# Root and silu tables loaded by dummy calls, norm weights multiplied beside the sum of squares, the last branch computed by columns

### What is the reference?

```python
h = rmsnorm(x, norm_mix_pre)
proj = h @ w_in
p_rwkv, p_conv, p_attn, p_gate = jnp.split(proj, IN_SPLITS, axis=-1)
y_a = rwkv7_time_mix(p_rwkv, ...)      # 512 wide
y_b = short_conv_mix(p_conv, conv_w)   # 512 wide
y_c = dilated_attention_mix(p_attn)    # 256 wide
g_a, g_b, g_c = jnp.split(jax.nn.sigmoid(p_gate), 3, axis=-1)
merged = g_a * (y_a @ wb[:512]) + g_b * (y_b @ wb[512:1024]) + g_c * (y_c @ wb[1024:])
x = x + rmsnorm(merged @ w_out, norm_mix_post)
h = rmsnorm(x, norm_ffn_pre)
gate, up = jnp.split(h @ w_ffn_in, 2, axis=-1)
x = x + rmsnorm((jax.nn.silu(gate) * up) @ w_ffn_out, norm_ffn_post)

def rmsnorm(x, g):
    return x * lax.rsqrt(jnp.mean(x * x, axis=-1, keepdims=True) + 1e-6) * g
```

### What was edited?

Branch 0's two slots hold other columns: before, each held two of the four row blocks of `w_branch` in all 1024 columns; after, each holds all four row blocks, in the columns 0 to 255 of either half for the first and 256 to 511 for the second. Each is a unit of its own in a PSUM bank of its own, with products 256 wide in place of 512, and its gating and adding follow it. The list of steps sets `m_turn` 0 and `out` 0 ahead of `m_turn` 1. On ScalarE a dummy activation on one column, of root, of silu and of root again, stands ahead of the first root, the first silu and the last root. On VectorE the first and the last norm multiply the product by the norm's weights once the squares are summed, and then, in one instruction for each 256 columns, multiply by the inverted root and add the residual.

```diff
@@ -105,7 +105,7 @@
     slots += near_values + [("pv_far", 0), ("pv_far", 1), ("pv_near",)]
     slots += gate(2) + branch(2) + gate(1) + gate(0) + branch(1)
 
-    slots += branch(0) + [("m_turn",)] + [("out", i) for i in range(4)]
+    slots += branch(0) + [("m_turn", 0), ("out", 0), ("m_turn", 1)] + [("out", i) for i in range(1, 4)]
     up = lambda m: [("up", m, i) for i in range(4 if UP_WIDTH[m] == 256 else 2)]
     slots += up(0)
     for m in range(1, UPS):
@@ -157,7 +157,7 @@
                 for i in range(KEYS // P):
                     add(None, u, "turn", spec[1], i, cost=213)
             elif kind == "m_turn":
-                for a in range(4):
+                for a in (2 * spec[1], 2 * spec[1] + 1):
                     add(None, None, "m_turn", a, cost=213)
             elif kind == "f_turn":
                 for a in range(UP_WIDTH[spec[1]] // P):
@@ -215,6 +215,11 @@
             products(u, n, kind, range(4 * spec[2], 4 * spec[2] + 4), 0, width=TAIL if kind == "tail" else OWN)
         elif kind == "pair":
             products(new_unit("own", spec[1]), n, "own", range(KT), 0, tiles=2, pitch=256)
+        elif spec[0:2] == ("branch", 0):
+            i = spec[2]
+            u = new_unit(*spec[0:2 + i])
+            for k in range(4):
+                add(n, u, "wide", kind, k, k * 512, 256, i * 256, 256, k == 3, cost=430)
         elif kind in ("gate", "branch"):
             u = new_unit(kind, spec[1]) if spec[2] == 0 else units.index((kind, spec[1]))
             for i in range(2):
@@ -905,11 +910,16 @@
 
             stream(unit_end[OUT])
 
+            def load_table(function):
+
+                s.activation(small[:, 44:45], eps, function)
+
             def root(i):
 
                 act.wait_ge(z_summed, i + 1)
                 s.activation(rstd(i), ps[:, 0, i:i + 1], ACT.Sqrt, bias=eps, scale=1.0 / D).then_inc(z_root, 1)
 
+            load_table(ACT.Sqrt)
             act.wait_ge(products_done, marks[unit_end[OUT]])
             s.activation(squares, ps[:, bank(OUT)], ACT.Square, accum_out=small[:, 40:41]).then_inc(squared_z, 1)
             root(0)
@@ -918,7 +928,9 @@
                 last = s.activation(squares[:, quarter[q]], z[:, quarter[q]], ACT.Square, accum_out=small[:, 41 + q:42 + q])
             last.then_inc(squared_z, 1)
             root(1)
+            load_table(ACT.Silu)
             stream(len(steps) + 9)
+            load_table(ACT.Sqrt)
             act.wait_ge(products_done, slot_mark(N_SLOTS - 1))
             s.activation(squares, ps[:, 4], ACT.Square, accum_out=small[:, 43:44]).then_inc(squared_z, 1)
             root(2)
@@ -1077,15 +1089,10 @@
                     dve.wait_ge(sums_read, i + 1)
                     link(v.tensor_tensor(merged[:], merged[:], term[:], ALU.add))
                 else:
-                    for q in range(2):
-                        c = quarter[q]
-                        last = v.tensor_tensor(term[:, c], src[:, c], gate[:, c], ALU.mult)
-                        if q == 1:
-                            last.then_inc(sums_read, 1)
-                            dve.wait_ge(sums_read, i + 1)
-                        else:
-                            link(last)
-                        v.tensor_tensor(merged[:, c], merged[:, c], term[:, c], ALU.add).then_inc(merged_made, 1)
+                    c = quarter[i - 2]
+                    v.tensor_tensor(term[:, c], src[:, c], gate[:, c], ALU.mult).then_inc(sums_read, 1)
+                    dve.wait_ge(sums_read, i + 1)
+                    v.tensor_tensor(merged[:, c], merged[:, c], term[:, c], ALU.add).then_inc(merged_made, 1)
 
             def gate_up(u):
                 m = units[u][1]
@@ -1241,14 +1248,16 @@
                 dve.wait_ge(rstd_made, i + 1)
 
             stream(first_of_slot[S_FFN])
-            invert(0)
             dve.wait_ge(late_loaded, 32)
+            dve.wait_ge(squared_z, 1)
             for q in range(2):
                 c = quarter[q]
-                v.scalar_tensor_tensor(out=z[:, c], in0=ps[:, bank(OUT), c], scalar=rstd(0), in1=gains[:, 0, c], op0=ALU.mult,
-                                       op1=ALU.mult).then_inc(z_read, 1)
-                dve.wait_ge(z_read, q + 1)
-                v.tensor_tensor(z[:, c], z[:, c], x_own[:, c], ALU.add).then_inc(x_added, 1)
+                v.tensor_tensor(z[:, c], ps[:, bank(OUT), c], gains[:, 0, c], ALU.mult).then_inc(z_read, 1)
+            invert(0)
+            dve.wait_ge(z_read, 2)
+            for q in range(2):
+                c = quarter[q]
+                v.scalar_tensor_tensor(out=z[:, c], in0=z[:, c], scalar=rstd(0), in1=x_own[:, c], op0=ALU.mult, op1=ALU.add).then_inc(x_added, 1)
             pre = par(C_FPRE, KT).rearrange("p (c a) -> p a c", c=2)
             for q in range(2):
                 dve.wait_ge(h_turned, q + 1)
@@ -1256,11 +1265,14 @@
                                 pre[:, 2 * q:2 * q + 2].unsqueeze(3).broadcast_to((P, 2, 2, OWN)), ALU.mult).then_inc(h_kept, 1)
             invert(1)
             stream(len(steps) + 9)
+            dve.wait_ge(squared_z, 3)
+            for q in range(2):
+                last = v.tensor_tensor(f_silu[:, q], ps[:, 4, quarter[q]], gains[:, 1, quarter[q]], ALU.mult)
+            link(last)
             invert(2)
             for q in range(2):
                 c = quarter[q]
-                link(v.scalar_tensor_tensor(out=f_tok[:, q], in0=ps[:, 4, c], scalar=rstd(2), in1=gains[:, 1, c], op0=ALU.mult, op1=ALU.mult))
-                v.tensor_tensor(z[:, c], f_tok[:, q], z[:, c], ALU.add).then_inc(out_made, 1)
+                v.scalar_tensor_tensor(out=z[:, c], in0=f_silu[:, q], scalar=rstd(2), in1=z[:, c], op0=ALU.mult, op1=ALU.add).then_inc(out_made, 1)
 
 
         @block.tensor
@@ -1628,6 +1640,9 @@
         elif kind == "gate":
             c = GATE_T * P + spec[1] * D
             part = rows(w_in[:, c:c + D], 2 * spec[2], 2 * spec[2] + 2)
+        elif spec[0:2] == ("branch", 0):
+            c = 256 * spec[2]
+            part = rows(np.concatenate([w_branch[:, c:c + 256], w_branch[:, HALF + c:HALF + c + 256]], axis=1), 0, 4)
         elif kind == "branch":
             k = 4 * spec[1] + 2 * spec[2]
             part = rows(w_branch, k, k + 2)
```

### Where does the old version spend its time?

How to read it: one execution, slowest core, us unless ns; L and a number is a source line. 1 busy time by engine, 2 the same in 40 slices (tenths; PEclk the granted TensorE clock), 3 DMA queues, 4 the chain that set the end, 5 groups by cost and what they waited for, 6 DMA issues and landing times.

```text
span 383.3 us, 8852 instructions; the slowest of 8 cores (371.2 to 383.3 us)
## 1 busy us (share of the span) xinstructions
PE 332.4 (87%) x3647; PEld 191.3 (50%) x3647; DVE 145.0 (38%) x334; ACT 117.6 (31%) x245; POOL 3.7 (1%) x11
## 2 busy tenths in 40 slices
PE   0998899999989979988999885898987789999962
PEld 0443434344778867977888563544322233333320
DVE  1517373434446623764046751465062020000001
ACT  2312766574730243112362041111331212000002
POOL 1000000000010000000000000000000000000000
PEclk9999888888888888888799997999998969999998
DMA  7999630303269144038578639999999999999980
GB/s 187 320 341 351 236 112 0 109 0 106 62 230 302 57 156 168 3 137 271 178 212 239 184 108 294 333 344 336 340 339 337 345 352 319 345 343 333 347 325 27
DMA packets 13159, 87.45 MB, mean 228 GB/s; under 512 B 1600, under 2 KB 1856, under 8 KB 3136
## 3 DMA queue, kind: packets, MB, share of 16 engines
q1 hardware_dynamic: 12672, 85.31, 67.2%
q0 software_dynamic: 448, 1.57, 1.3%
HBM read 86.62 MB, written 0.26 MB: 227 GB/s over the span
## 4 chain that ended last, share of the span: by engine, by line
PE 61%; DVE 11%; DMA 10%; issue 6%; ACT 6%; SPq 3%; DVEq 0%; ACTq 0%
PE ps L1305 20%; PE ps L1323 11%; DMA w_raw<-weights 10%; PE ps L1316 4%; SPq L614 3%; PE ps L1521 3%; PE ps L1361 2%; PE ps L1498 2%; PE ps L1352 2%; PE ps L1377 2%; DVE tt L1173 1%; PE ps L1488 1%; PE ps L1553 1%; PE ps L1546 1%; PE ps L1328 1%
## 5 line engine op out<-in xcount | busy, mean ns | idle before, releaser
L1305 PE MATMUL ps<-xn,w_raw 128*128 128x512 f32 x112 | 59.2, 692 | 1.8 <-DVE xn L965 1.8
L1305 PEld LDWEIGHTS ps<-xn,w_raw 128*128 128x128 f32 x112 | 24.2, 219 | 35.9 <-issue 35.9
L1305 PE MATMUL ps<-xg,w_raw 128*128 128x512 f32 x32 | 17.3, 696 | 10.0 <-DMA w_raw<-weights 10.0
L1096 DVE SCALAR_TENSOR_TENSOR f_tok<-ps,small,f_silu 128x256 f32<-128x256 f32 (+1 forms) x6 | 2.8, 462 | 55.1 <-ACT f_silu L787 55.1
L1316 PE MATMUL ps<-xs_own,w_raw 128*64 128x68 f32 (+1 forms) x576 | 23.6, 248 | 0.0
L1316 PEld LDWEIGHTS ps<-xs_own,w_raw 128*64 128x64 f32 x576 | 21.7, 159 | 1.2 <-issue 0.6
L1173 DVE TENSOR_TENSOR tt<-tt,ps 64x128 f32<-64x128 f32 (+1 forms) x48 | 13.8, 287 | 14.5 <-PE ps L1521 14.0
L1323 PE MATMUL ps<-w_raw,h_t 128*64 128x512 f32 x72 | 17.9, 634 | 0.2 <-DVE h_t L1255 0.2
L1305 PEld LDWEIGHTS ps<-xg,w_raw 128*128 128x128 f32 x32 | 7.1, 225 | 19.1 <-issue 19.1
L1193 DVE TENSOR_TENSOR state<-state,ps 128x256 f32<-128x256 f32 x7 | 2.9, 421 | 33.7 <-PE ps L1553 33.7
L1135 DVE TENSOR_TENSOR mt<-ps,consts 128x256 f32<-128x256 f32 x16 | 6.2, 421 | 23.8 <-PE ps L1501 12.0
(11 more groups left out here) (264 smaller groups left out, 532.1 us busy)
## 6 DMA issues: line engine op xcount, KB each, us to landing
w_raw<-weights SPq DMA_DIRECT2D x43, 1024.0 KB, 17.4
w_raw_rwkv<-weights SPq DMA_DIRECT2D x12, 1024.0 KB, 17.0
w_raw_xn<-weights SPq DMA_DIRECT2D x6, 1024.0 KB, 18.8
w_raw_att<-weights SPq DMA_DIRECT2D x5, 1024.0 KB, 20.6
w_raw_mix<-weights SPq DMA_DIRECT2D x4, 1024.0 KB, 11.6
x_win<-x_window SPq DMA_DIRECT2D x4, 512.0 KB, 10.9
w_raw<-x_tok SPq DMA_DIRECT2D x2, 1024.0 KB, 10.7
w_raw_score<-weights SPq DMA_DIRECT2D x2, 1024.0 KB, 20.6
```

Of the source, the lines that this page charges most:

```text
L1305: ins = t_.matmul(ps[:, bank(u), 0:many], w[:, c:c + P], given, start=(k == 0), stop=(k == KT - 1))
```

### How fast was the old version?

| | before |
|---|---|
| time, median of 3 | 381.33 us (379.37 to 385.28) |
| time of the profiled execution | 384.84 us |
| its span (slowest of 8 cores; all 371.2 to 383.3) | 383.3 us |
| TensorE busy | 332.4 us (87%) |
| VectorE busy | 145.0 us (38%) |
| ScalarE busy | 117.6 us (31%) |
| granted TensorE clock, median of cores 0 to 3 and of 4 to 7 | 0.953 and 0.895 |
| moved by DMA | 87.45 MB, mean 228 GB/s over the span |
| the same from 225 us to the end | 49.48 MB, mean 311 GB/s |

### What was predicted before the run?

From about 230 us the weight stream bounds the kernel; only the last norm is bound by its own ScalarE and VectorE chain. 1.28 + 0.9 - 0.1 = 2.1 us, with the middle 2.4 us, gives 378.9 us, range 376.2 to 381.3.

### Did it help?

The kernel now needs 0.74% less time.

Over 17 runs each, taken in turn, the changed kernel took 379.31 us as a median (377.11 to 396.67) and the kernel before 385.28 us (379.37 to 394.09). Runs in which one half of the chip ran at a lower clock are among these and are left out of the comparison; without them the ratio is 0.9926 with a 95% interval of 0.9899 to 0.9953, which on 381.33 us is 2.8 us less (1.8 to 3.9). The profiled execution took 377.57 us; its slowest core, core 6, spanned 375.9 us.

The account below looks back on a forecast made before the run.

Parts of the forecast that it names:

- the table load moved ahead: Last norm: the 1.28 us table load moves ahead of the last product's end, gaining 1.28 us.
- two passes instead of four behind the root: Last norm: two pairs of a 0.48 and a 0.43 us pass become two passes of 0.48 us, 0.9 us less.
- the multiplications by the weights: Last norm: two multiplications run beside the small product and the root, and may delay the reciprocal by 0.1 us.
- The middle: Around branch 0 and the output product: TensorE saves 4 to 5 us but waits for the last slot; counted 0 to 0.5 us.
- the stream slow as the engines crowd closer together: Weight stream from 230 us on: 2.8% off its rate costs 4.0 us against 2.1 us won, giving 383.2 us.
- the first wait: TensorE, 293.97 to 296.50 us, after branch 0: 2.5 us, of which computing by columns should hide some 2 us.
- The second wait: TensorE, 303.54 to 310.34 us, after the output product: 6.8 us, cut some 2.2 us by table load and two VectorE passes.
- within 2%: Whole kernel: time within 2% of before, chance 0.91; faster by over 2% 0.06, slower by over 2% 0.03.

### Why was the prediction right in its mechanism and missed in sizes?

**The main cause.** The changed kernel is 2.8 us faster (ratio 0.9926, 0.9899 to 0.9953), and the traces put 2.1 to 2.2 us of it on the last norm, which follows the last slot of weights. From the last product's end to the end of the span it took 7.2 us before and 5.1 us after. With only the last norm changed, the kernel was 2.0 us faster (ratio 0.9949, 0.9899 to 0.9999).

**Its parts held, near enough.** The prediction counted 1.28 us for the table load moved ahead, 0.9 us for two passes instead of four behind the root, and 0.1 us lost to the multiplications by the weights. From the start of the small product to the end of the root it took 1.92 us before and 0.64 us after: 1.28 us. From the root's end to the reciprocal's start it took 0.10 us before and 0.25 us after, because VectorE was still multiplying: 0.15 us lost. From the reciprocal's start to the end of the last sum it took 2.21 us before and 1.15 us after: 1.06 us, not 0.9, since the four passes took 1.94 us with the gaps between them, which the prediction left out (their own times add up to 1.82), and the two new ones follow each other so closely that they take 0.88 us and not 0.96. The sum is 2.19 us, where the prediction had 2.1.

The Trainium skill, "ScalarE: Activation LUTs", section "What ACT_TABLE_LOAD costs", states about 1.28 us for the load and about 1.38 us more to drain, 2.66 us for every switch of table set. The trace agrees with the load, 1.28 us, but not with the rest: taking this switch off the path shortened it by 1.28 us, with ScalarE empty when the load began.

**The middle was worth nothing that the runs can tell, as forecast, and the reason is shown.** The prediction held that the time saved around branch 0 and the output norm would be spent waiting for weights, and gave it 0 to 0.5 us. With all of the change but the last norm, TensorE began the feed-forward 12.9 to 13.2 us after branch 0 on every core, instead of 16.4 us or more, and the ratio was 1.002 (0.9976 to 1.0065); in the feed-forward its cores then waited 6.8 to 10.9 us for weights, against 2.2 to 5.9 us in the kernel before (9.6 and 3.2 us on the slowest core of each). With half the bytes loaded from the output product on and the same work for TensorE, it never waited for a slot there, and the changed kernel was 8 us (5 to 11) faster than the kernel before under the same loads, or 6.5 us by the means, of which its stages explain 5.4 us. So the saving is real, and the stream hides it. Nor did the stream slow as the engines crowd closer together, which was the prediction's way to a slower kernel: from 310 to 360 us it moved 332 to 340 GB/s on the eight cores before and 334 to 339 GB/s after. On the slowest core of the changed kernel it ran at 341 to 345 GB/s with its engines full in the two windows looked at. The Trainium skill, "HBM Reference", section "Specifications (TRN2)", states about 358 GB/s for each core when both cores of a pair stream; the trace stays a little below.

**The step that failed: how much of the first wait can be hidden.** The prediction took the 2.5 us between the end of branch 0 and the output product as time in which TensorE stands, and let computing by columns hide some 2 us of it. But TensorE turns `merged` in that time, and of the 2.5 us it waited for only 1.28 + 0.46 = 1.74 us, less than the 2 us to be hidden. The two turns before, on core 7 (the wait in brackets):

```profile
295.23 0.41 PE L1334 MATMUL ps<-consts,merged 128*128 128x128 f32 x2 [1.28 <-DVE merged L1088]
296.09 0.41 PE L1334 MATMUL ps<-consts,merged 128*128 128x128 f32 x2 [0.46 <-DVE merged L1088]
```

The change hid 0.9 us: from branch 0's end to the output product's end it took 8.7 us instead of 9.6. The first turn, its copy by ScalarE and the start of the output product still follow branch 0 one by one (1.08 us), and the second turn moved in between the output products (0.37 us). The second wait shrank by 2.6 us, where the prediction had 2.2. Together TensorE won 3.4 us, under the 4 to 5 us forecast. As all of it is off the path, the time did not show the error.

**The time: the sum held for the ratio, not for the plain medians.** The prediction took 2.4 us off 381.33 us, the median of three runs, and gave 378.9 us; 379.31 us was measured, inside its range. The ratio of 0.9926 gives 2.8 us (1.8 to 3.9), which holds the 2.4 us. The ten runs of the changed kernel that enter it have a mean of 378.3 us, and 378.3 / 0.9926 = 381.1 us, so the level that the sum starts from was not off there. But the plain medians of 17 runs, 385.28 and 379.31 us, are 6.0 us apart, two and a half times the forecast. This failed too: the prediction had no term for what moves a plain median beyond the change. No run here ties the 3.2 us above 2.8 us to the change, and their cause stays open. Its 0.91 for "within 2%" said little about a gain that the runs do tell from none.

**What stays open.** The 2.8 us measured and the 2.2 us of the last norm differ by less than the interval. Whether the middle gives some tenths of a microsecond on top was not settled, nor what the half loads' 6.5 or 8 us hold beyond the 5.4 us of their stages; that too lies inside the interval.

### What carries over to other kernels?

Before a shortened wait is credited, look at the DMA engines beside it: if they have no gap there and the kernel ends on the last bytes, the saved time comes back as a wait for data. What stands behind the last transfer counts in full, so a table load of 1.28 us that stands there is the first thing to move ahead of it. Halving the bytes while the work stays is a cheap test of which of the two limits holds, and the slowest core is the one to read the slack from: here that of the kernel before waited 3.2 us for weights in the feed-forward, the others 2.2 to 5.9 us.

### What did the runs show of the hardware?

Cores of one chip can run the same stage at different granted clocks while the whole is not slower (377.57 us, where the median is 379.31). In the profiled run of the changed kernel the windows of 300 to 360 us show, for core 0 and then for core 2:

```profile
300.00:360.00 60.00, 60.00 (x250) 20.00 (x248) 2.42 (x5) 4.23 (x10) 0.00 (x0) 0.83 1.00 337
```

```profile
300.00:360.00 60.00, 54.22 (x264) 18.94 (x262) 2.77 (x6) 4.60 (x11) 0.00 (x0) 1.00 0.99 335
```

Core 0 was granted 0.83 of 2.4 GHz as a mean, had no wait for weights left and took 74.0 us from its first to its last product of the feed-forward; core 2, at 1.00, the full 2.4 GHz, took 70.4 us with 6.4 us of waits. On core 0 TensorE no longer waited for the stream, so time that it saves ahead of the feed-forward should count there; no run here shows that.
